# Strassen's seven products in the input projection of a hybrid attention and SSD layer, with convolved columns and tables kept in memory

## Chip, cores and metric
The kernel runs on one core of a Trainium2 chip. The metric is the device time of one execution in microseconds, median over runs. PE is TensorE, DVE is VectorE, ACT is ScalarE, POOL is GpSimd, SP the engine that issues nearly all transfers.

## What is computed
One layer on x (1024 tokens x 1024), float32:

```
u      = x * (1 + scale) + shift              # from c @ w_ada + b_ada
proj   = u @ w_in                             # 1024 x 4304
q_lat, kv_lat, z_attn, xbc, dt_raw, z_ssm = split(proj, (384, 320, 1024, 1536, 16, 1024))
o_attn = mla(rms_norm(q_lat), rms_norm(kv_lat), rope, 8 heads, causal softmax) * silu(z_attn)
xbc    = silu(causal depthwise conv of width 4 over tokens)   # 12 tiles of 128 channels
o_ssm  = SSD in 8 chunks of 128 tokens over 16 heads, gated by silu(z_ssm), rms_norm
out    = layer_norm(2**0.25 * x + gate * (concat(o_attn, o_ssm) @ w_out))
```

## The kernel before
All work is written out for five engine queues, with semaphores between them; each queue runs in program order. Projections are held transposed: a column tile of `w_in` (128 columns) is the stationary side, u (8 tiles of 128 input features x 1024 tokens) the moving one. Each fp32 product is made of three matmuls of fp32r operands, high x high, high x low, low x high (`three`, L753 to L757). High parts are copied by ACT (`high`, L1178 to L1182), low parts are a subtraction by POOL (`split_tile`, L661 to L664), of 128x1024 per tile. A tile is 2 halves of 512 tokens x 8 x 3 = 48 matmuls (`proj_tile`, and `proj_part` at L856 in the chunks).

Order of the work. First the modulation of u; tiles 0 to 5 are the latents (tile 2 holds the keys' rope columns and dt). Tiles 6 to 17 are the 12 tiles that the convolution takes; DVE convolves each in four ops (L1634 to L1637: one tensor_scalar, three scalar_tensor_tensor) and ACT applies silu. The result stays in `cx` (13 x 128 x 1024). Between them DVE makes the gate row, dt and its running sums, the keys' rope and, from the squares of the latents (L1619 to L1625), their norms (sum on PE at L838, reciprocal L1645, scaling L1648).

Then come 8 chunks of SSD. In chunk c, PE runs the 96 matmuls of two gate tiles (`z_attn`, `z_ssm`) as 12 parts of 8, laid between the chunk's own work (`chunk`, L884 to L911): turning of the stage tile `stg` (L893 to L897), two pairs of y rounds (L873, L875), new states (L910). DVE copies `stg` from `cx` (L1752), takes four results out of PSUM (L1718 to L1722), then does four rounds (`ssd_round`: L1689, L1691, four of L1695, L1702, L1706), adds y outputs (L1714), makes `xdte` (L1739) and carries the state (L1745, L1749). The states of chunk c must be summed before the turning of chunk c + 1. ACT does the exponentials (L1276, L1280), silu of the gate tiles (L1272) and the high parts; POOL the skip product `xd` (L686) and two low parts per chunk. SP loads each weight tile when the low part before it on its buffer is done (`load_tile`, L424 to L429), reloads the decay tiles (L456) and stores.

After the chunks come 8 heads of attention, which begin with projection units (from L979 on scores), and the output projection with the layer norm.

## Time and profile before

| | us |
|---|---|
| median of 3 runs | 935.5 |
| lowest, highest | 934.63, 935.82 |
| span of the profiled execution | 932.6 |
| conv tiles 10 to 17 | 145.8 to 233.5 |
| chunks | 233.5 to 468 |
| busy: PE, DVE, ACT, POOL | 898.0, 672.0, 462.3, 216.4 |

The span runs from the first to the last instruction; the time of a run also has what lies around it, and the page gives no total of the profiled execution itself. A row of the timeline has start and duration of a group of instructions; durations of one engine overlap by a pipeline's depth, so rates are read from start to start. A wait is idle time of an engine and what ended it.

### The profile page before, as it was taken

The page shows a single profiled execution, that of the slowest core. Times are in us where ns is not written, and L with a number is a line of the kernel's source. Part 1 is how long each engine was busy: PE and PEld are TensorE (multiplying, and loading weights), DVE is VectorE, ACT ScalarE, POOL GpSimd, SP SyncE. Part 2 cuts the span into 40 slices and gives each one's busy share as a digit, 9 for nine tenths or more (in the row PEclk, how much of TensorE's full clock was granted, in tenths as well). Part 3 has the DMA queues.
Part 4 walks back from the last instruction along what each step waited for, and adds up shares of the span by engine and source line. Part 5 has one row for each costly group of instructions (what it writes and reads, how often), then busy time and mean ns, then how long its engine had stood idle before and what let it go on. Part 6 is the DMA issues. An engine that isn't in the chain of part 4 may idle for free.

```text
span 932.6 us, 13480 instructions
## 1 busy us (share of the span) xinstructions
PE 898.0 (96%) x4737; PEld 747.7 (80%) x4737; DVE 672.0 (72%) x1078; ACT 462.3 (50%) x727; POOL 216.4 (23%) x116
## 2 busy tenths in 40 slices
PE   4999999999999999999989999999999999999995
PEld 3788778788878788877878888888888788888884
DVE  6977489966877677777656766766766758457977
ACT  3654243533544554346457667666675934323421
POOL 1022212322212122121561323413315000002412
PEclk9999999999999999999999999999999999999998
DMA  9973204411234424444660422431422549534611
GB/s 297 320 280 96 63 22 160 112 46 45 66 116 136 140 86 134 135 135 127 178 215 15 147 64 88 147 105 44 146 104 90 181 154 407 194 135 152 204 51 79
DMA packets 110044, 126.27 MB, mean 135 GB/s; under 512 B 10646, under 2 KB 84599, under 8 KB 110007
## 3 DMA queue, kind: packets, MB, share of 16 engines
q1 hardware_dynamic: 109600, 124.95, 41.5%
q10 hardware_dynamic: 406, 0.84, 0.3%
q8 instruction: 22, 0.36, 0.2%
q14 instruction: 16, 0.12, 0.0%
HBM read 93.98 MB, written 27.85 MB: 131 GB/s over the span
## 4 chain that ended last, share of the span: by engine, by line
PE 71%; issue 12%; DVE 6%; SPq 5%; ACT 3%; POOL 1%; DMA 1%; DVEq 0%; ACTq 0%; POOLq 0%
PE bank L856 17%; PE bank L755 13%; PE bank L757 12%; PE bank L756 12%; PE bank L994 3%; SPq L404 2%; PE bank L979 2%; PE bank L873 2%; PE bank L983 2%; PE bank L982 2%; PE bank L980 2%; PE bank L981 2%; POOL wl L664 1%; PE bank L910 1%; PE bank L875 1%
## 5 line engine op out<-in xcount | busy, mean ns | idle before, releaser
L664 POOL TENSOR_TENSOR wl<-wraw,wh 128x1024 fp32r<-128x1024 f32 x31 | 78.1, 2520 | 199.0 <-ACT wh L1182 199.0
L755 PE MATMUL bank<-uh,wh 128*128 128x512 f32 x272 | 107.9, 397 | 2.8 <-DVE ul L1534 2.2
L756 PE MATMUL bank<-ul,wh 128*128 128x512 f32 x272 | 106.1, 390 | 0.0
L757 PE MATMUL bank<-uh,wl 128*128 128x512 f32 x272 | 106.0, 390 | 0.0
L856 PE MATMUL bank<-uh,wh 128*128 128x512 f32 x256 | 102.7, 401 | 0.0
L856 PE MATMUL bank<-ul,wh 128*128 128x512 f32 x256 | 101.2, 395 | 0.0
L755 PE MATMUL bank<-owh,mxh 128*128 128x512 f32 x256 | 100.1, 391 | 0.0
L856 PE MATMUL bank<-uh,wl 128*128 128x512 f32 x256 | 99.9, 390 | 0.0
L757 PE MATMUL bank<-owh,mxl 128*128 128x512 f32 x256 | 99.7, 390 | 0.0
L756 PE MATMUL bank<-owl,mxh 128*128 128x512 f32 x256 | 99.7, 389 | 0.0
L1280 ACT ACTIVATE dec<-dec 128x512 f32<-128x512 f32 x32 | 20.3, 633 | 113.1 <-DVE dec L1695 113.1
L1365 ACT ACTIVATE prob<-bank,small 128x1024 f32<-128x1024 f32 (+3 forms) x64 | 47.5, 743 | 34.2 <-DVE small L1798 34.0
L1840 DVE TENSOR_TENSOR owl<-owr,owh 128x1024 fp32r<-128x1024 f32 x32 | 41.0, 1280 | 32.6 <-ACT owh L1408 32.6
L755 PEld LDWEIGHTS bank<-uh,wh 128*128 128x128 f32 x272 | 51.3, 189 | 15.0 <-DVE ul L1534 3.1
L1811 DVE TENSOR_TENSOR ptl<-bank,pth 128x512 fp32r<-128x512 f32 (+1 forms) x96 | 50.2, 551 | 16.2 <-ACT pth L1384 15.8
L757 PEld LDWEIGHTS bank<-uh,wl 128*128 128x128 f32 x272 | 51.2, 188 | 10.7
L756 PEld LDWEIGHTS bank<-ul,wh 128*128 128x128 f32 x272 | 51.2, 188 | 10.7 <-issue 0.5
L1408 ACT ACTIVATE owh<-owr 128x1024 fp32r<-128x1024 f32 x32 | 33.8, 1057 | 50.9 <-PE bank L757 34.8
L856 PEld LDWEIGHTS bank<-ul,wh 128*128 128x128 f32 x256 | 48.1, 188 | 12.5 <-issue 3.0
L856 PEld LDWEIGHTS bank<-uh,wh 128*128 128x128 f32 x256 | 48.1, 188 | 11.5 <-issue 1.7
L755 PEld LDWEIGHTS bank<-owh,mxh 128*128 128x128 f32 x256 | 48.1, 188 | 10.3 <-DVE mxl L1842 0.3
L757 PEld LDWEIGHTS bank<-owh,mxl 128*128 128x128 f32 x256 | 48.0, 188 | 10.1
(231 smaller groups left out, 2207.7 us busy)
## 6 DMA issues: line engine op xcount, KB each, us to landing
wraw<-in_w_in SPq DMA_DIRECT2D x33, 512.0 KB, 3.7
owr<-in_w_out SPq DMA_DIRECT2D x32, 512.0 KB, 4.6
wada<-in_w_ada SPq DMA_DIRECT2D x16, 512.0 KB, 6.0
dec<-acum_scratch SPq DMA_DIRECT2D x32, 256.0 KB, 3.8
proj_scratch<-ost SPq DMA_DIRECT2D x16, 512.0 KB, 4.7
xin<-in_x SPq DMA_DIRECT2D x8, 512.0 KB, 6.0
cx<-in_w_ada SPq DMA_DIRECT2D x1, 4096.0 KB, 16.7
ssm_scratch<-xd SPq DMA_DIRECT2D x8, 512.0 KB, 5.4
```

Of the source, the lines that this page charges most:

```text
L404: sp.dma_start(wada[:, k % 4, :, part * P:(part + 1) * P], ada[:, :, part, k, :]).then_inc(ada_in[k % 4], 16)
L664: pool.tensor_tensor(wl[:, p], wraw[:, p], wh[:, p].bitcast(F32), ALU.subtract).then_inc(w_split, 1)
L755: pe.matmul(dst, ah, bh, start=start, stop=False)
L756: pe.matmul(dst, ah, bl, start=False, stop=False)
L757: return pe.matmul(dst, al, bh, start=False, stop=stop)
L856: mm = pe.matmul(bk(2 * p + n), a[:, p, k, :], b[:, k, n * HB:(n + 1) * HB], start=(k == 0 and q == 0), stop=(k == KT - 1 and q == 2))
L994: mm = pe.transpose(bk(4 + n % 2)[:, (t - t0) * P:(t - t0 + 1) * P], prob[:, i % 2, t * P:(t + 1) * P], ident[:])
L1280: act.activation(dec[:, r, :], dec[:, r, :], ACT.Exp).then_inc(dec_ready, 1)
L1365: act.activation(prob[:, i % 2, 0:n], score_view(i), ACT.Exp, bias=small[:, 8 + i % 2:9 + i % 2], accum_out=small[:, 12 + i % 2:13 + i % 2 ...
L1408: act.activation(owh[at][:], owr[q][:], ACT.Copy).then_inc(e_hi, 1)
L1811: dve.tensor_tensor(ptl[:, t0:t0 + w, q], bk(4 + n % 2)[:, 0:w * P].rearrange("p (t q) -> p t q", q=P), pth[:, t0:t0 + w, q].bitcast(F32), ...
L1840: dve.tensor_tensor(owl[at][:], owr[q][:], owh[at][:].bitcast(F32), ALU.subtract).then_inc(e_split, 1)
```

## The change
Tiles 0 to 9 stay as they were, with three weight slots for two. The other 24 column tiles, 8 conv tiles and 16 gate tiles, are taken as 12 pairs. A pair is a 2 x 2 block product: two column tiles, two halves of the input features, two halves of the tokens. It is computed with seven products of 4 x 3 matmuls each (Strassen in Winograd's form) for eight. Differences of u are made once: four DVE ops of 128x2048, their high parts by ACT and low parts by POOL. Sums and differences of the weights are made for each pair by POOL: four ops of 128x512, and seven of 128x512 for the low parts, for two of 128x1024. Four products of a pair are copied from PSUM by ACT, three are added by DVE to what was copied; products 0, 2 and 6 share one bank and run on from each other there. The loads of pair q + 1 wait for the last low parts of pair q.

To make room, the convolved tiles are stored to DRAM and each chunk's stage tile is loaded from there (the copy L1752 goes); the rope tables, the keys' rope and the gate row are also stored and loaded again; the product of decay and C replaces the decay in place. A chunk on PE is now product 0, turning, products 1 to 3, y rounds 0 and 1, products 4 and 5, y rounds 2 and 3, product 6, new states. DVE does round 2 ahead of the outputs of rounds 0 and 1.

```diff
+PAIRS = PAIRS_XBC + CHUNKS
+PRODUCT_SLOT = (2, 3, 6, 4, 5, 0, 1)
+PRODUCT_BANK = ("q", "p", "q", "r", "q", "r", "q")
...
+            def load_pair(q):
+                if isinstance(q, int) and q < PAIRS_XBC:
+                    cols = [W_XBC + (LATE + 2 * q + p) * P for p in range(2)]
+                else:
+                    cols = [address(w + (q - PAIRS_XBC) * P) for w in (W_ZATT, W_ZSSM)]
+                src = [w3[:, :, bass.ds(col, P)] for col in cols]
+                for p in range(2):
+                    if isinstance(q, int) and q == 0:
+                        sp.wait_ge(w_split, NORMAL - 1 + p)
+                    else:
+                        sp.wait_ge(pair_split, 7 * q + p - 1)
+                    sp.dma_start(wraw[:, p], src[p]).then_inc(w_in_sem[p], 16)
+
...
+            def load_stage(c):
+                src = scx[bass.ds(address(c), 1)].rearrange("a p j l -> (a p) j l")
+                sp.wait_ge(g_ready, 4 * c)
+                sp.wait_ge(xd_ready, c)
+                sp.dma_start(stg[:], src).then_inc(stg_in, 16)
...
+            def split_pair(q):
+
+                a11, a12, a21, a22, s1, s2 = pair_parts()
+                pool.wait_ge(w_in_sem[0], 16 * q + 80)
+                pool.wait_ge(w_in_sem[1], 16 * q + 96)
+                pool.tensor_tensor(s1, a21, a22, ALU.add).then_inc(pair_sum, 1)
+                pool.wait_ge(pair_sum, 4 * q + 1)
+                pool.tensor_tensor(s2, s1, a11, ALU.subtract).then_inc(pair_sum, 1)
+                split_product(0, q, a11)
+                pool.tensor_tensor(a11, a11, a21, ALU.subtract).then_inc(pair_sum, 1)
+                split_product(1, q, a12)
+                pool.wait_ge(pair_sum, 4 * q + 2)
+                pool.tensor_tensor(a12, a12, s2, ALU.subtract).then_inc(pair_sum, 1)
+                split_product(2, q, s2)
+                split_product(3, q, s1)
+                pool.wait_ge(pair_sum, 4 * q + 3)
+                split_product(4, q, a11)
+                if isinstance(q, int) and q == 0:
+                    split_difference(3)
+                pool.wait_ge(pair_sum, 4 * q + 4)
+                split_product(5, q, a12)
+                split_product(6, q, a22)
...
+            def product(i, q, odd):
+
...
+                    pe.wait_ge(proj_evac, 2 * NORMAL)
+                d = {"q": bk(3) if odd else bk(0), "p": bk(1), "r": bk(2)}[PRODUCT_BANK[i]]
+                at = PRODUCT_SLOT[i]
+                for k in range(4):
+                    hi, lo = {0: (u_half(0, k, 0), u_half(1, k, 0)), 1: (u_half(0, k + 4, 0), u_half(1, k + 4, 0)),
+                              2: (diff_hi[:, 0, k, :], diff_lo[:, k + 4, HB:S]), 3: (diff_hi[:, 1, k, :], diff_lo[:, k, 0:HB]),
+                              4: (diff_hi[:, 2, k, :], diff_lo[:, k, HB:S]), 5: (u_half(0, k + 4, 1), u_half(1, k + 4, 1)),
+                              6: (u_half(0, k, 1), diff_lo[:, k + 4, 0:HB])}[i]
+                    mm = three(d, wh[:, at, k, :], wl[:, at, k, :], hi, lo, k == 0 and i in (0, 1, 3),
+                               k == 3, True)
+                mm.then_inc(prod_ready, 1)
...
+            for q in range(PAIRS_XBC):
+                for i in range(7):
+                    product(i, q, q % 2 == 1)
...
+            def chunk(c, odd, more):
+
+                q = c + PAIRS_XBC
+                first = isinstance(c, int) and c == 0
+                product(0, q, odd)
+                if first:
+                    product(1, q, odd)
+                turn_stage(c)
+                if not first:
+                    product(1, q, odd)
+                product(2, q, odd)
+                product(3, q, odd)
+                if first:
+                    product(4, q, odd)
+                    pe.wait_ge(state_new, 1)
+                y_pair(0, c)
+                if not first:
+                    product(4, q, odd)
+                product(5, q, odd)
+                if first:
+                    product(6, q, odd)
+                y_pair(2, c)
+                if not first:
+                    product(6, q, odd)
+                if more:
+                    new_states(c)
+
+            chunk(0, False, True)
+            with pe.Fori(0, 3) as c2:
+                chunk(2 * c2 + 1, True, True)
+                chunk(2 * c2 + 2, False, True)
+            chunk(CHUNKS - 1, True, False)
...
+            def high_product(i, q):
+
+                if i < 2:
+                    act.wait_ge(w_in_sem[0], 16 * q + 80)
+                elif i < 6:
+                    act.wait_ge(pair_sum, 4 * q + {2: 2, 3: 1, 4: 3, 5: 4}[i])
+                else:
+                    act.wait_ge(w_in_sem[1], 16 * q + 96)
...
+                else:
+                    act.wait_ge(prod_ready, 7 * q + i - 6)
+                part = (wraw[:, 0, 0:4], wraw[:, 0, 4:8], wxy[:, 1], wxy[:, 0], wraw[:, 0, 0:4], wraw[:, 0, 4:8],
+                        wraw[:, 1, 4:8])[i]
+                act.activation(wh[:, PRODUCT_SLOT[i]], part, ACT.Copy).then_inc(pair_high, 1)
...
+            def copy_product(i, q, odd, dst):
+
+                act.wait_ge(prod_ready, 7 * q + i + 1)
...
+            for q in range(PAIRS_XBC):
+                j, odd = LATE + 2 * q, q % 2 == 1
...
+                copy_product(0, q, odd, one[:, halves[0]])
+                high_product(0, q + 1)
+                high_product(1, q + 1)
+                copy_product(2, q, odd, one[:, halves[1]])
+                high_product(2, q + 1)
+                act.wait_ge(conv_done, LATE if q == 0 else j - 2)
+                copy_product(3, q, odd, two[:, halves[1]])
+                high_product(3, q + 1)
+                conv_silu(j - 2)
+                high_product(4, q + 1)
+                conv_silu(j - 1)
...
+                copy_product(6, q, odd, two[:, halves[0]])
...
+            def z_gates(q, c, odd, n):
+
+                if n == 0:
+                    act.wait_ge(prod_added, 3 * q + 3)
+                    act.activation(ost[:, 0, :], ost[:, 0, :], ACT.Silu).then_inc(z_done, 1)
+                    act.activation(ost[:, 1, halves[1]], ost[:, 1, halves[1]], ACT.Silu)
+                else:
+                    act.wait_ge(prod_ready, 7 * q + 7)
+                    act.activation(ost[:, 1, halves[0]], bk(3) if odd else bk(0), ACT.Silu).then_inc(prod_copied, 1)
...
+                if not first:
+                    act.wait_ge(z_out[0], 16 * c)
+                    copy_product(0, q, odd, ost[:, 0, halves[0]])
+                if more and not first:
+                    high_product(0, q + 1)
                 exp_decay(0, c)
-                exp_rows(1, c)
+                exp_rows(2, c)
+                exp_rows(3, c)
                 exp_decay(1, c)
+                if more:
+                    high_product(1, q + 1)
+                else:
+                    act.wait_ge(prod_ready, 7 * PAIRS - 5)
+                    latent_high(0)
+                    latent_high(1)
+                copy_product(2, q, odd, ost[:, 0, halves[1]])
+                if not first:
+                    act.wait_ge(z_out[1], 16 * c)
+                copy_product(3, q, odd, ost[:, 1, halves[1]])
+                if more:
+                    high_product(2, q + 1)
+                    high_product(3, q + 1)
...
+            def add_product(i, q, odd, dst):
+
+                dve.wait_ge(prod_ready, 7 * q + i + 1)
+                dve.wait_ge(prod_copied, 4 * q + {1: 1, 4: 3, 5: 2}[i])
+                src = {1: bk(1), 4: bk(3) if odd else bk(0), 5: bk(2)}[i]
+                return dve.tensor_tensor(dst, src, dst, ALU.add).then_inc(prod_added, 1)
...
+            for q in range(PAIRS_XBC):
+                j, odd = LATE + 2 * q, q % 2 == 1
+                one, two = (conv_in(j + p)[:, 3:3 + S] for p in range(2))
+                add_product(1, q, odd, one[:, halves[0]])
+                if q == 0:
+                    for t in (2, 3, 4, 0, 1):
+                        latent_norm(t)
+                if q == PAIRS_XBC - 1:
+                    dve.wait_ge(prod_added, 3 * q + 1)
+                    conv(j, 0, HB)
+                add_product(4, q, odd, two[:, halves[1]])
+                add_product(5, q, odd, one[:, halves[1]])
+                dve.wait_ge(prod_added, 3 * q + 3)
+                if q == PAIRS_XBC - 1:
+                    dve.wait_ge(prod_copied, 4 * q + 4)
+                    conv(j + 1, 0, P)
+                    conv(j, HB, S)
+                    dve.wait_ge(lat_ready, LAT)
+                    dve.wait_ge(silu_done, LAST_X + 1)
...
+                ssd_round(2, c)
                 y_out_round(0, c)
                 y_out_round(1, c)
-                ssd_round(2, c)
                 ssd_round(3, c)
-                if not more:
...
-                dve.tensor_tensor(xdte[:].rearrange("p (h d) -> p h d", h=16), xdt[:].rearrange("p (h d) -> p h d", h=16),
...
+            def whole_chunk(c, odd, more):
+                q = chunk(c, odd, more)
+                add_product(1, q, odd, ost[:, 0, halves[0]])
+                add_product(5, q, odd, ost[:, 0, halves[1]])
+                chunk_end(c, q, odd, more)
```

## Rows read from the trace of the kernel before

**Rows 1.** The page, part 1: busy us (share of the span), instructions.
```profile
PE 898.0 (96%) x4737; PEld 747.7 (80%) x4737; DVE 672.0 (72%) x1078; ACT 462.3 (50%) x727; POOL 216.4 (23%) x116
```

**Rows 2.** Waits of PE: who was waited for, us in total, times, longest.
```profile
PE bank L774 <- DMA xin<-in_x: 13.7, 2, 9.2
```

**Rows 3.** Busy time by stretch: conv tiles, and six chunks.
```profile
145.80:233.50 87.70, 87.12 (x384) 71.83 (x384) 68.58 (x47) 34.12 (x40) 21.46 (x8) 1.00 0.32 92
262.00:439.60 177.60, 177.60 (x1078) 142.60 (x1077) 128.90 (x265) 85.96 (x116) 39.79 (x18) 1.00 0.42 125
```

**Rows 4.** Timeline of PE around one chunk: start, us, engine, line, op.
```profile
318.03 0.44 PE L873 MATMUL bank<-dec,xdt 128*64 128x128 f32 x4
...
319.93 1.98 PE L910 MATMUL bank<-xdte,bdt 128*128 128x512 f32 x4
...
347.45 0.44 PE L873 MATMUL bank<-dec,xdt 128*64 128x128 f32 x4
```

**Rows 5.** Groups of POOL, shapes apart: busy us, mean ns, idle before.
```profile
L664 POOL TENSOR_TENSOR wl<-wraw,wh 128x1024 fp32r<-128x1024 f32 x31 | 78.1, 2520 | 199.0 <-ACT wh L1182 199.0
...
L686 POOL TENSOR_TENSOR xd<-stg,dsk 128x1024 f32<-128x1024 f32 x7 | 13.3, 1897 | 103.6 <-DMA ssm_scratch<-xd 103.6
...
L693 POOL TENSOR_TENSOR hwl<-hwr,hwh 128x512 fp32r<-128x512 f32 x4 | 5.2, 1288 | 11.8 <-ACT hwh L1324 11.8
```

**Rows 6.** Timeline of DVE, two convolutions.
```profile
174.67 0.80 DVE L1634 TENSOR_SCALAR cx<-xr,colv 128x1024 f32 x1
175.62 2.71 DVE L1636 SCALAR_TENSOR_TENSOR cx<-xr,colv,cx 128x1024 f32 x2
178.48 1.28 DVE L1637 SCALAR_TENSOR_TENSOR cx<-xr,colv,cx 128x1024 f32 x1
...
181.17 4.70 DVE L1636 SCALAR_TENSOR_TENSOR cx<-xr,colv,cx 128x1024 f32 x2
```

**Rows 7.** Timeline of POOL in the same stretch.
```profile
180.96 2.40 POOL L664 TENSOR_TENSOR wl<-wraw,wh 128x1024 fp32r<-128x1024 f32 x1 [7.29 <-ACT wh L1182]
```

**Rows 8.** Timeline of all engines near the end.
```profile
853.74 1.30 POOL L719 TENSOR_TENSOR yn<-yn,lgb 128x512 f32<-128x512 f32 x1 [137.23 <-ACT yn L1499]
...
854.58 1.54 DVE L1840 TENSOR_TENSOR owl<-owr,owh 128x1024 fp32r<-128x1024 f32 x1 [2.26 <-ACT owh L1408]
...
855.12 2.15 POOL L720 TENSOR_TENSOR yn<-yn,lbb 128x512 f32<-128x512 f32 x1
```

**Rows 9.** Timeline of all engines, first rounds of one chunk.
```profile
328.02 1.28 DVE L1722 TENSOR_TENSOR xdt<-bank,bdt 128x512 f32<-128x512 f32 x2
...
328.62 2.39 POOL L664 TENSOR_TENSOR wl<-wraw,wh 128x1024 fp32r<-128x1024 f32 x1
...
329.21 1.81 DVE L1689 TENSOR_TENSOR cdv<-dec,bdt 128x4 f32<-128x4 f32 x1
...
333.50 0.16 DVE L1689 TENSOR_TENSOR cdv<-dec,bdt 128x4 f32<-128x4 f32 x1
...
335.54 0.69 DVE L1706 TENSOR_TENSOR dec<-dec,cbs 128x512 f32<-128x512 f32 x1
```

**Rows 10.** The page, part 6: loads of projection weights, KB each, us to landing.
```profile
wraw<-in_w_in SPq DMA_DIRECT2D x33, 512.0 KB, 3.7
```

**Rows 11.** Timeline of DVE, last op of the latents' squares.
```profile
120.70 1.23 DVE L1625 TENSOR_TENSOR rb<-rb,cx 128x1024 f32<-128x1024 f32 x1
```

**Rows 12.** Groups of DVE, shapes apart: the reciprocal.
```profile
L1645 DVE RECIPROCAL rb<-rb 128x1024 f32<-128x1024 f32 x2 | 13.1, 6553 | 2.3 <-ACT rb L1235 2.3
```

**Rows 13.** Line 838, the latents' sums on PE: duration, first and last start.
```profile
L838 PE MATMUL bank<-rb,ones x8: 591/592/595, 131.3 to 134.3; 128*128 128x512 f32 x8
```

**Rows 14.** Timeline of PE, head units to the first scores.
```profile
468.94 0.47 PE L755 MATMUL bank<-qlh,hwh 128*128 128x512 f32 x1 [0.57 <-issue]
...
482.67 0.47 PE L979 MATMUL bank<-knh,qnh 128*128 128x512 f32 x1 [1.15 <-DVE qr L1789]
```

**Rows 15.** Line 456, reloads of the decay tiles: us to landing.
```profile
DMA to landing us min/median/max: 3.1/3.8/11.9
```

More of the change, by code:

```diff
@@ L874, in y_pair, with turn_stage @@
                         for q in range(2):
-                            mm = pe.matmul(d[q], state[:, own[q]], cts[:, r % 2, of[q]], start=False, stop=True)
+                            mm = pe.matmul(d[q], state[:, own[q]], decays(r)[:, of[q]], start=False, stop=True)
                     mm.then_inc(y_ready, 1)
-            def chunk(c, fills):
-                parts = iter([(p, n, part) for p in range(2) for n in range(2) for part in range(3)])
-                assert sum(fills) == 12
-                def fill(count):
-                    for _ in range(count):
-                        p, n, part = next(parts)
-                        proj_part(p, n, part, 2 * c + 18 + p)
-                fill(fills[0])
-                pe.wait_ge(stage_ready, c + 1)
-                if not isinstance(c, int) or c > 0:
+            def turn_stage(c):
+                pe.wait_ge(stg_in, 16 * c + 32)
+                if isinstance(c, int) and c == 0:
+                    pe.wait_ge(stage_ready, 1)
+                else:
                     pe.wait_ge(state_new, c + 1)
@@ L1259, in _ @@
[L1259 to L1272 removed]
+            high_difference(2)
@@ L1593, in _ @@
             dve.wait_ge(gate_in, 16)
[L1594 removed]
+            for t in range(6):
+                gate_term(t, t)
             dve.wait_ge(consts, 5)
[L1596 to L1598 removed]
+            dve.wait_ge(dt_v, 3)
@@ L1649, in _ @@
                                          ALU.mult, ALU.mult).then_inc(lat_ready, 1)
-            ch.loop(0, 6)
-            with dve.Fori(1, 5) as j2:
-                ch.base, ch.n = ch.start + 6 * (j2 - 1), 0
-                for p in range(2):
-                    j = 2 * j2 + p
-                    conv(j, p, lambda k, j=j: colv[:, bass.ds(j + (C_CONVW + 12 * k), 1)],
-                         colv[:, bass.ds(j + C_CONVB, 1)], cx[:, bass.ds(j, 1), :].rearrange("p a s -> p (a s)"))
-            ch.end(4)
```

899 lines of the change are left out of this document (525 added, 374 removed).

## The prediction

> **What bounds the kernel now.** I read the page's busy shares, then PE's waits, then each engine's timeline in the two stretches that the change rewrites. PE is busy 96% of the span [rows 1], its longest wait in total is the start's 13.7 us for x [rows 2]. The reader should see that an op's booked time is no rate: a 512-column matmul is booked at some 0.39 us, but they overlap, and the conv-tile stretch has 384 of them in 87.12 busy us [rows 3]: **0.227 us each**, 10.9 a tile. In the conv-tile stretch (145.8 to 233.5 us) and in the chunk stretch (262 to 439.6, six chunks) PE has no gap worth the name, while DVE is busy 78% and 73%, POOL 24% and 22% [rows 3]. A chunk takes 347.45 - 318.03 = 29.42 us [rows 4]: 96 x 0.227 = 21.8 of projection, 7.6 of SSD (two pairs of y rounds at 1.9, new states 2.0, and the 1.8 left for turning). Granted clock is 1.00 in both stretches.
>
> **What the change removes.** 12 pairs go from 96 matmuls to 7 x 4 x 3 = 84 of the same shape: 144 x 0.227 = **-32.6 us**, all on the path. A product is 12 matmuls, 2.72 us; a pair 19.0 instead of 21.8; a chunk 26.7.
>
> **What it adds on POOL.** Per pair, two subtractions of 128x1024 (2.5 us each) become four sums and seven subtractions of 128x512. The nearest row for that shape is 1.29 us [rows 5], so 11 x 1.29 = 14.2 for 5.0 us. In a chunk the skip product (1.90) comes on top: 16.1 of 26.7 us. Four subtractions of 128x2048 for the differences of u are added once (twice 2.39, 4.7 each). By its own time POOL fits.
>
> **Why it doesn't fit beside DVE.** Two STTs of a convolution take 2.71 us alone and 4.70 when POOL's 2.40 us subtraction starts with them [rows 6, 7]: DVE waited until POOL was done and then ran at its usual speed. The reverse: the 1.54 us DVE op of [rows 8] began at 854.58, POOL's op of 853.74 ended at 855.04, and 855.04 + 1.08 is its end; POOL's next, issued 855.12, ends 857.27, 1.15 after DVE let go. So ops with two SBUF tensor inputs on DVE and POOL's take turns, one whole instruction at a time, with a POOL turn of 128x512 worth about 1.2 us. Tiny ops wait as well: a 128x4 op took 1.81 us, to 331.02, exactly POOL's end (328.62 + 2.39), against 0.16 in the next round; the ops that read PSUM just before it ran through at their usual 0.64 each [rows 9].
> The Trainium skill (SBUF — State Buffer, "SBUF: two separate sides") states this as an exclusive lock on a shared port pair, held by whichever op starts first for its whole instruction, and not a split of bandwidth. By that rule, the trace agrees (4.70 = 2.71 + 2.0), a short op behind a long one pays the long one's length; by a split of bandwidth the small ops of a round would pay next to nothing, and the sum would stay near -33 us.
>
> **The chunk, step by step** (T=0 is the start of product 0). PE: product 0 to 2.7, turning to 4.5, products 1 to 3 to 12.7, y rounds 0/1, products 4 and 5, y rounds 2/3, product 6, states. DVE: from 4.6 four ops from PSUM (2.0), then rounds of 2.65 us (333.50 to 335.54 + 0.69, less the overlap, in [rows 9]), eight port ops each. With no POOL in the way rounds 0 and 1 end at 11.9, a us before PE asks, and nothing stalls. But the next pair's weights can be loaded only once the last subtractions of the present one are done, at T of 1 to 4, and land 3.7 us later [rows 10]. From T = 5 to 8 on POOL has four ops ready (two sums, the first product's low part, a difference): 4 x 1.2 = 4.8, of which some 4 fall on rounds 0 and 1. Round 1 then ends at 15.3 to 16.2 and PE waits 1.7 to 2.6 us for it. Round 1's exponential also releases ACT's high part of product 1, hence four more POOL ops (product 1, a difference, products 2 and 3) exactly while DVE runs round 2: +4.8 again, round 2 at about 23, the y outputs 0.9, round 3 at 26 to 26.9. PE wanted round 3 one y round after T = 21.7 to 22.6. It gets it 3 to 4 us late; product 6, states follow: **31.8 to 32.7 us a chunk, 32.2**, for 26.7. Bounds: no turn in the way, 26.7; all twelve POOL ops in the way of DVE's chain from new state to new state (turning 1.8, PSUM ops 2.0, rounds 10.6, outputs and xdte 2.8, product 6 and states 4.8, state sum 1.2: 23.2), 38. Seven chunks prepare a next pair: 7 x 5.5 = **+38.5**; the eighth has only its own. The stage copy (1.9) that DVE loses and the three sums from PSUM (3 x 0.69) that it gains cancel, and the latter need no port.
>
> **The conv pairs.** Per pair the port must carry 11 x 1.2 = 13.2 of POOL and two convolutions (0.80 + 3 x 1.28 + gaps = 5.05 each [rows 6]; 3.9 of it port): 21, against PE's 19.0. DVE's own chain is 10.1 + 3 sums 2.1 = 12.2, plus about seven turns waited for, 8.4: **20.6 a pair**. The start is worse. Conv 0 is free once the squares are done (nine ops of 1.23 [rows 11], an estimated start at 103, so 115) and meets the differences of u and one tile's split on POOL (4.7 + 2.4 + 4.7): about 129 instead of 120. ACT stands behind it with silu 0, the roots, the third difference and three high parts, so tile 8 is copied out at about 146. Then conv 2 alternates with pair 0's splits (5 -> 10), the reciprocal takes 6.6 [rows 12], and ACT asks for pair 1's weights before it copies product 2 of pair 0, weights whose load waits for POOL's product 5: pair 0 ends near 184, where 19 us would end it at 165. Three pairs at 20.6 to 21: product 6 of pair 3 ends near 247; by PE alone 145.8 + 4 x 19.04 = 222. That is **+24.5**. Bounds: 0, and +37 (each of the 8 convolutions' port ops behind a POOL op and the latent norms (5 x 1.3) too: 26 a pair for three pairs). Conv 11 and the first stage copy come late to the turning of chunk 0: **+5** (0 to 9).
>
> **At nothing.** The four differences on DVE (9.5 us) move its early chain back; the squares then end at 115 to 117, before PE wants them, a tile (10.9) earlier than its 131.3 of now [rows 13]; if that cover is gone, up to 4 us. Extra issues on SP (12 stores of convolved tiles, 8 stage loads, tables) lie in an in-order queue; the one with a due time is the stage load, released after round 3 (T = 27), due 2.7 us after the next T = 0: 8 us for some 5. Keys' rope reload at the end of the chunks: due after 482.67 - 468.94 = 13.7 us of head units [rows 14], needs about 11; bound +3. gate_b from scratch comes 10 tiles before its use.
>
> **Sum.** -32.6 + 24.5 + 5 + 38.5 + 0.5 = +36 on a span of 932.6: 968.6. The page gives no total time of that execution; the runs (935.5, 934.6 to 935.8) lie 2.9 above the span, so **971 us**.
>
> **Rivals.**
> A, the turns cost nothing (faster). Place: rounds 0 to 3 of each chunk. The port carries 15 us of POOL and some 10 of DVE in 26.7, so it can fit if POOL's ops fall where DVE reads PSUM or waits. For it: 25 < 26.7, and DVE idles 27% now. Against: the four ops after each load and the four after round 1 are released by the very events that release DVE's rounds. It decides if round 1 ends by T = 13.6. Then 935.5 - 32.6 + 0 to 8 of start effects: 903 to 911.
> B, half of it: weights land late enough (T > 12) that only one group of four hits, 29.3 a chunk, and pairs at 19.5: -32.6 + 12 + 2 + 18 = 0, between 915 and 945, either sign.
> C, the forecast: 945 to 1000; high end 34 a chunk and +33 in the conv pairs.
> D, the change doesn't do what it says: the 144 are counted in the diff; what starts behind semaphores lose in the whole conv stretch is 0.6 us now [rows 3], so with seven starts a pair for four D is worth 1 to 5 us on any case.
> E, transfers decide: a stage load of more than 8 us under four neighbours (the slowest reload of a decay tile took 11.9 [rows 15]) would add 4 a chunk, 1000.
>
> **Chances.** C with D and E 0.76, B 0.14, A 0.10. No change means within 0.2%, what a measurement here can tell. Faster: A and 0.09 of B, 0.19; same: 0.02 of B, 0.01 of C, 0.03; slower 0.78. The range leaves A (0.10) and a tail above out: 918 to 1000; C's own range is 945 to 1000.
>
> **What would show it.** In the profile after: POOL's added ops at 1.2 to 2.4 us, DVE's 128x4 and 128x128 ops of rounds 0 and 2 stretched by a us or more each; PE waiting for DVE's `dec` ahead of y rounds 1 and 3, some 5 us a chunk; a chunk of 32 us; the first turning near 257 us instead of 237. Wrong if PE is gapless in the chunks, or if its waits name ACT or a DMA.

## The result, and the profile after

The changed kernel takes **995.3 us** (median of 4 runs, 992.9 to 997.2), the kernel before 935.7: a ratio of **1.0638, 95% interval 1.0620 to 1.0655**. The forecast was 971 us in a range of 918 to 1000, slower at 0.78. Direction and range hold, and the median lies 24 us above the point. The profiled execution has a span of 991.1 us, to be compared with the forecast's 968.6.

The page of the changed kernel, parts 1, 2 and 6, beside [rows 1] and [rows 10]:

```profile
PE 895.7 (90%) x4593; PEld 737.5 (74%) x4593; DVE 759.0 (77%) x1117; ACT 473.5 (48%) x785; POOL 380.6 (38%) x228
...
PEclk9999997999879999999988999999999999999998
...
wraw<-in_w_in SPq DMA_DIRECT2D x33, 512.0 KB, 5.4
```

PE has 144 matmuls less and is as busy as before, 90% of a longer span. POOL grew by 164 us, DVE by 87, and the clock row has sevens and eights. The waits of PE (released by, us in total, times, longest), of which only the second is of the size of [rows 2]:

```profile
PE bank L1078 <- DVE dec L2044: 25.6, 13, 3.2
PE bank L951 <- DMA xin<-in_x: 14.0, 2, 9.3
PE bank L932 <- ACT ost L1440: 9.7, 1, 9.7
PE bank L932 <- ACT xrb L1440: 9.1, 3, 4.8
PE bank L932 <- ACT xra L1440: 6.1, 2, 4.1
PE bank L1091 <- DMA stg<-conv_scratch: 4.9, 1, 4.9
PE bank L932 <- POOL ckl L875: 3.8, 1, 3.8
```

To see where the time went I cut each run at the turnings (PE's eight transposes of the stage, one set a chunk). All from the timelines of PE:

```
run                   first turning   first chunk   a middle chunk (mean of 6)   last turning to end
before                    237.2          29.4               29.4                      489.5
after                     260.6          39.7               32.1                      498.1
forecast                  257            32.2               32.2                      486.2
e1 write only             250.7          35.1               26.9                      501.1
e2 half turns             268.8          42.5               31.4                      497.4
e3 handover               261.4          39.9               32.1                      492.6
e4 chunk0                 261.0          35.1               32.2                      498.5
e5 fill long              249.3          34.0               26.7                      498.9
e6 before, more POOL      239.3          33.8               37.4                      495.3
e7 hold                   260.1          43.4               33.9                      499.2
e8 combined               260.7          35.1               31.3                      491.3
e9 start fill             250.4          40.5               32.3                      497.6
e10 start order           261.5          35.6               31.4                      491.2
e11 stage early           259.9          34.9               31.2                      493.4
e12 no turns              240.0          30.4               26.9                      492.9
```

The forecast's row has the 257 and 32.2 of its text and the rest by difference (its own terms, 237.2 - 4 x 2.72 + 24.5 + 5, give 255.8 for the first turning). The execution of e1 that was profiled is its longest, 950.1 us; its other four lie at 943.1 to 943.8, so its row may be up to 7 us too long in all.

The 22.5 us by which the span misses the forecast are 3.6 up to the first turning, 7.5 in the first chunk and 11.9 behind the last turning, less 0.5 in the middle. The middle chunks are the forecast's. Their mechanism in the changed kernel: VectorE (start, duration), rounds 1 and 2 of a chunk,

```profile
403.50 1.25 DVE L2030 COPY cdv<-lanes 128x4 f32<-128x4 f32 x1
404.67 0.15 DVE L2031 TENSOR_TENSOR cdv<-dec,bdt 128x4 f32<-128x4 f32 x1
404.86 4.21 DVE L2036 SCALAR_TENSOR_TENSOR dec<-dec,bdt,mask_ls 128x128 f32<-128x128 f32 x4
...
409.76 0.69 DVE L2044 TENSOR_TENSOR dec<-dec,cbs 128x512 f32<-128x512 f32 x1
410.37 1.26 DVE L2030 COPY cdv<-lanes 128x4 f32<-128x4 f32 x1
411.55 0.15 DVE L2031 TENSOR_TENSOR cdv<-dec,bdt 128x4 f32<-128x4 f32 x1
411.73 4.10 DVE L2036 SCALAR_TENSOR_TENSOR dec<-dec,bdt,mask_ls 128x128 f32<-128x128 f32 x4
...
418.06 1.14 DVE L2036 SCALAR_TENSOR_TENSOR dec<-dec,bdt,mask_ls 128x128 f32<-128x128 f32 x4
```

GpSimd over the same stretch,

```profile
403.02 1.71 POOL L821 TENSOR_TENSOR wxy<-wraw 128x512 f32<-128x512 f32 x1 [2.98 <-DMA wraw<-in_w_in]
404.81 1.28 POOL L823 TENSOR_TENSOR wxy<-wxy,wraw 128x512 f32<-128x512 f32 x1
406.05 1.34 POOL L814 TENSOR_TENSOR wl<-wraw,wh 128x512 fp32r<-128x512 f32 x1
407.35 1.31 POOL L825 TENSOR_TENSOR wraw<-wraw 128x512 f32<-128x512 f32 x1
```

and PE:

```profile
410.51 0.44 PE L1078 MATMUL bank<-dec,xdt 128*64 128x128 f32 x4 [2.46 <-DVE dec L2044]
...
412.17 0.63 PE L933 MATMUL bank<-diff_lo,wh 128*128 128x512 f32 x1
412.59 0.63 PE L934 MATMUL bank<-diff_hi,wl 128*128 128x512 f32 x1
```

The four mask operations take 4.21 and 4.10 us while GpSimd's groups of four run, 1.14 in round 3 when it is idle; a copy of four columns takes 1.25. PE waits 2.46 us, and the matmuls behind the wait are 0.42 apart instead of 0.23: the granted clock was 0.54 to 0.61 from 411 to 415, that is for most of it the lower of the clock's two levels, 1.2 of 2.4 GHz.

### The profile page after: what moved, and what is told of

Its sections match the earlier page's. It is cut to its first block, busy times and chain, and to the rows that moved or that the text cites. A ratio compares the mean times of both kernels' runs of the same rounds, so it can differ in the third digit from the quotient of the medians.

```text
span 991.1 us, 13509 instructions
## 1 busy us (share of the span) xinstructions
PE 895.7 (90%) x4593; PEld 737.5 (74%) x4593; DVE 759.0 (77%) x1117; ACT 473.5 (48%) x785; POOL 380.6 (38%) x228
## 4 chain that ended last, share of the span: by engine, by line
PE 50%; DVE 25%; issue 6%; ACT 5%; DMA 5%; POOL 5%; SPq 4%; DVEq 0%; ACTq 0%; POOLq 0%
PE bank L932 12%; PE bank L934 12%; PE bank L933 12%; DVE dec L2036 8%; PE bank L1214 3%; ACT dec L1550 2%; SPq L470 2%; DMA wraw<-in_w_in 2%; DVE cdv L2030 2%; PE bank L1199 2%; PE bank L1203 2%; PE bank L1202 2%; PE bank L1200 1%; POOL diff_lo L804 1%; PE bank L1201 1%
## 5 line engine op out<-in xcount | busy, mean ns | idle before, releaser
L932 PE MATMUL bank<-uspan,wh 128*128 128x512 f32 x352 | 145.9, 414 | 8.4 <-ACT xra L1440 2.0
L934 PE MATMUL bank<-uspan,wl 128*128 128x512 f32 x352 | 139.1, 395 | 0.0
L814 POOL TENSOR_TENSOR wl<-wraw,wh 128x512 fp32r<-128x512 f32 x60 | 97.1, 1628 | 76.5 <-ACT wh L1435 76.5
L933 PE MATMUL bank<-uspan,wh 128*128 128x512 f32 x304 | 119.4, 393 | 0.0
L932 PEld LDWEIGHTS bank<-uspan,wh 128*128 128x128 f32 x352 | 67.5, 192 | 27.8 <-issue 11.5
L2036 DVE SCALAR_TENSOR_TENSOR dec<-dec,bdt,mask_ls 128x128 f32<-128x128 f32 x128 | 83.8, 715 | 1.1
L932 PE MATMUL bank<-diff_hi,wh 128*128 128x512 f32 x144 | 63.1, 438 | 21.6 <-ACT ost L1440 9.7
L933 PE MATMUL bank<-diff_lo,wh 128*128 128x512 f32 x192 | 80.7, 420 | 0.0
L934 PEld LDWEIGHTS bank<-uspan,wl 128*128 128x128 f32 x352 | 67.1, 191 | 14.7
L933 PEld LDWEIGHTS bank<-uspan,wh 128*128 128x128 f32 x304 | 57.9, 190 | 13.5 <-issue 2.2
L1658 ACT ACTIVATE prob<-bank,small 128x1024 f32<-128x1024 f32 (+3 forms) x64 | 47.6, 744 | 32.3 <-DVE small L2150 32.1
L1435 ACT ACTIVATE wh<-wraw 128x512 fp32r<-128x512 f32 x60 | 36.2, 623 | 55.4 <-DMA wraw<-in_w_in 40.9
L934 PE MATMUL bank<-diff_hi,wl 128*128 128x512 f32 x144 | 60.6, 421 | 0.0
```

What stands on the lines that cost most here:

```text
L814: pool.tensor_tensor(wl[:, at], part, wh[:, at].bitcast(F32), ALU.subtract).then_inc(pair_split, 1)
L932: pe.matmul(dst, ah, bh, start=start, stop=False, skip_group_check=running)
L933: pe.matmul(dst, ah, bl, start=False, stop=False, skip_group_check=running)
L934: return pe.matmul(dst, al, bh, start=False, stop=stop, skip_group_check=running)
L1435: act.activation(wh[:, PRODUCT_SLOT[i]], part, ACT.Copy).then_inc(pair_high, 1)
L1658: act.activation(prob[:, i % 2, 0:n], score_view(i), ACT.Exp, bias=small[:, 8 + i % 2:9 + i % 2], accum_out=small[:, 12 + i % 2:13 + i % 2 ...
```

## The experiments

T is the prediction's theory that operations of GpSimd and VectorE take turns, for whole instructions. The rivals are named in each text. Ratios are to the kernel before, on the same chip. Medians are of four or five runs, in e5, e7 and e9 of two.

### Turns taken away, the work left as long

e1, in all pairs but the first:

```diff
-                pool.tensor_tensor(dst, a, b, op)
+                pool.tensor_tensor(dst[:, 0, 0:4], a[:, 0, 0:4], b[:, 0, 0:4], op)
+                for k in range(4):
+                    for lo, hi in ((4 if k == 0 else 0, 64), (64, 128)):
+                        ins = pool.memset(dst[:, k, lo:hi].bitcast(F32), 0.01 + 0.01 * k)
```

> The changed kernel, with GpSimd's eleven operations of every pair but the first turned into fills of constants that read nothing from memory (each still begins with a 4-column operation of the old kind, to carry its wait); order, waits and semaphores stay, and the time that GpSimd spends should stay near 1.1 us each. Left out: the real weight sums and low parts of these pairs. Theory T (GpSimd's and VectorE's operations with two memory inputs take turns): the turns are gone, the four mask operations of rounds 1 and 2 fall from 4.2 to 1.1 us, PE's waits for VectorE's `dec` fall from 25.6 us to under 6, a middle chunk goes from 32.0 to 26.7 to 27.5 us, the three pairs after the first from some 22.5 to 19 to 20, the whole from 995 to 935 to 955 us. Theory L (the length and lateness of GpSimd's work and of the loads behind it decide, not the turns): since the work is as long, the chunk stays at 31 to 32 us and the time within 10 us of 995.

943.3 us, ratio 1.0085 (1.0068 to 1.0101): 52 us less than the changed kernel. A middle chunk takes 26.7 us (the mean of 26.9 has one of 27.7), the granted clock is 1.00 over all six. But an operation took 0.88 us on GpSimd, not 1.1, so e5 made it longer, with sixteen fills:

```diff
-                    for lo, hi in ((4 if k == 0 else 0, 64), (64, 128)):
+                    for lo in range(0, 128, 32):
```

> As the run with fills of constants, but in sixteen fills of 32 columns for each of GpSimd's operations in place of eight of 64, so that GpSimd is busy for longer with each (over 1.1 us, beside 0.88 there and 1.28 for the real operation). The same is left out. Theory T (turns): nothing of it takes a turn but the 4-column operations, so a middle chunk stays at 26.7 to 27.0 us and the time within 5 us of that run's 943. Theory L (the length of GpSimd's work decides): the chunk goes back a good part of the way from 26.7 to 32.0, 28.5 us or more, and the time to over 955.

946.4 us, a middle chunk of 26.73, with GpSimd busy for 95.4 us in the six chunks (103.7 in the changed kernel, 73.3 in e1). VectorE and GpSimd in e5:

```profile
396.80 1.04 DVE L2041 COPY cdv<-lanes 128x4 f32<-128x4 f32 x1
...
397.88 1.14 DVE L2047 SCALAR_TENSOR_TENSOR dec<-dec,bdt,mask_ls 128x128 f32<-128x128 f32 x4
```
```profile
396.31 0.63 POOL L814 TENSOR_TENSOR wxy<-wxy,wraw 128x4 f32<-128x4 f32 x1
396.87 0.94 POOL L817 MEMSET wxy<- 128x28 f32 x16
397.77 0.20 POOL L814 TENSOR_TENSOR wl<-wraw,wh 128x4 fp32r<-128x4 f32 x1
397.90 0.94 POOL L817 MEMSET wl<- 128x28 f32 x16
```

The four mask operations run through in 1.14 us beside a fill. Only copies stood, this one until all sixteen fills of 396.87 were done, at 397.81. Theory L is out: what costs the 5.4 us a chunk is what GpSimd reads, not how long or late it works. Nor is it that fills are short: if a mask operation had to wait for single fills of 0.06 us (0.94 / 16), four would show up to 0.2 us, and they took 1.14, as alone.

e9 did the same for the four differences of u at the start:

```diff
-                pool.tensor_tensor(lo, part, hi.bitcast(F32), ALU.subtract).then_inc(diff_split, 1)
+                pool.tensor_tensor(lo[:, 0, 0:4], part[:, 0, 0:4], hi[:, 0, 0:4].bitcast(F32), ALU.subtract)
+                for k in range(4):
+                    for at in range(0, HB, 64):
+                        ins = pool.memset(lo[:, k, (4 if k + at == 0 else at):at + 64].bitcast(F32), 0.001)
```

> The changed kernel, with GpSimd's four 128x2048 low parts of u's differences turned into fills of a constant (each after a 4-column operation of the old kind). Left out: those low parts. Theory T: VectorE's last sum of squares (5.5 us in the changed kernel, 1.2 alone), the 128x3 operation behind it (2.0 us) and conv tile 0's first operation (5.0 us for 0.8) each stood behind one of GpSimd's subtractions; without the two differences there, conv tile 0 ends 7 to 9 us earlier than at 132.3, pair 0's two product copies wait less, the first turning comes at 250 to 256 us instead of 260.6 and the time falls by 5 to 11 us. Rival: ScalarE's order (its copy of conv tile 2 stands behind two high parts and the sum they need) and the two reciprocals set the start; the first turning moves by under 3 us.

984.3 us, first turning 250.4: 11.0 and 10.2 us less, the time at T's upper end. The changed kernel there, VectorE and GpSimd:

```profile
115.53 5.52 DVE L1943 TENSOR_TENSOR rb<-rb,sqs 128x1024 f32<-128x1024 f32 x1
...
121.34 1.95 DVE L1948 TENSOR_SCALAR colv<-colv 128x3 f32<-128x3 f32 x1
123.32 5.02 DVE L1956 TENSOR_SCALAR cvb<-xrb,colv 128x1024 f32<-128x1024 f32 x1
...
136.91 6.55 DVE L1965 RECIPROCAL rb<-rb 128x1024 f32<-128x1024 f32 x1
```
```profile
114.38 5.58 POOL L804 TENSOR_TENSOR diff_lo<-xin,diff_hi 128x2048 fp32r<-128x2048 f32 x1 [12.49 <-ACT diff_hi L1418]
119.92 3.34 POOL L794 TENSOR_TENSOR wl<-wraw,wh 128x1024 fp32r<-128x1024 f32 x1
123.22 4.58 POOL L804 TENSOR_TENSOR diff_lo<-xin,diff_hi 128x2048 fp32r<-128x2048 f32 x1
138.72 4.60 POOL L804 TENSOR_TENSOR diff_lo<-xin,diff_hi 128x2048 fp32r<-128x2048 f32 x1 [10.93 <-ACT diff_hi L1418]
```

The last square waits until 119.96, a three-column operation behind the tile's split, the first convolution's first operation until 127.8. The reciprocal, with one input and at its usual 6.55, waits for nobody and holds up nobody.

### Turns added where there is no Strassen

e6, in the kernel before:

```diff
                 pool.wait_ge(w_hi, tile + 1)
+                for n in range(2):
+                    pool.tensor_tensor(wl[:, p], wraw[:, p], wh[:, p].bitcast(F32), ALU.subtract).then_inc(extra_split, 1)
+                    pool.wait_ge(extra_split, extra + n + 1)
```

> The kernel before, no Strassen in it, with GpSimd's subtraction for each of the 14 tiles of the chunk loop done three times instead of once: four more 128x1024 operations a chunk, 9.6 to 10 us of turns, which puts GpSimd at some 17 us a chunk, what it has in the changed kernel. Theory T: turns of GpSimd (16.7 us) and of VectorE (13 to 15 us) no longer fit into 29.42 us, VectorE's small mask operations stretch by 2.4 us each time, and a chunk grows to 31 to 34 us, 935 to 945 to 965 us, with PE waiting for VectorE. Theory F (the chunk's length in the changed kernel comes from the order of seven products and their semaphores): a chunk stays within 0.5 us of 29.42, and the time within 3 us of 935.

994.5 us, ratio 1.0627 (1.0604 to 1.0649), as large a loss as the change's, with none of its arithmetic. A chunk takes 37.4 us, above T's range: three subtractions stand in a row, and two such groups meet the rounds in each chunk. PE's first wait and one group's cover in e6:

```profile
PE bank L878 <- DVE dec L1711: 33.6, 15, 3.6
```
```profile
366.71 5.54 DVE L1700 SCALAR_TENSOR_TENSOR dec<-dec,bdt,mask_ls 128x128 f32<-128x128 f32 x4
```
```profile
364.26 4.87 POOL L667 TENSOR_TENSOR wl<-wraw,wh 128x1024 fp32r<-128x1024 f32 x2 [7.39 <-ACT wh L1187]
369.21 2.37 POOL L669 TENSOR_TENSOR wl<-wraw,wh 128x1024 fp32r<-128x1024 f32 x1
```

5.54 is 1.14 and some 4.4 of GpSimd's: small operations let it in between them, and the 2.4 us length of a turn is paid about twice. T also left out the clock here. Behind the waits of one chunk, 3.42 us at 373.69 and 1.05 at 376.33, the granted clock was 0.50 or 0.51 from 375 to 381. PE was busy for 4.95 us of these six, so by my estimate half of that, some 2.5 us, is the clock's part of the 8 us that a chunk grew by; the two waits are 4.5.

### Size and place of the turns

e2 cuts each of GpSimd's operations of a pair in two:

```diff
-                pool.tensor_tensor(dst, a, b, op)
+                for k in range(0, 4, 2):
+                    r = slice(k, k + 2)
+                    ins = pool.tensor_tensor(dst[:, r], a[:, r], b[:, r], op)
```

> The changed kernel, with each of GpSimd's eleven 128x512 operations of a pair done as two of 128x256; the same elements, the same result. Theory T (whole-instruction turns): a VectorE operation that is kept waiting waits 0.65 us instead of 1.2, so the four mask operations of rounds 1 and 2 (4.2 us) take 2.5 to 3.2, a middle chunk falls from 32.0 to 29 to 30.5 us, the whole from 995 to 965 to 985 us. Theory S (the two engines share a bandwidth and slow each other in proportion): the number of elements is the same, so nothing falls; with GpSimd's fixed cost per operation it gets 0 to 5 us slower.

1001.2 us, ratio 1.0709: 6 us slower. In the middle chunks it helps, 31.4 for 32.1, less than T said. Round 1 of VectorE in e2:

```profile
412.21 0.70 DVE L2038 COPY cdv<-lanes 128x4 f32<-128x4 f32 x1
...
413.00 3.07 DVE L2044 SCALAR_TENSOR_TENSOR dec<-dec,bdt,mask_ls 128x128 f32<-128x128 f32 x4
416.00 1.22 DVE L2049 TENSOR_TENSOR lanes<-lanes,stg 128x512 f32<-128x512 f32 x1
417.13 1.21 DVE L2052 TENSOR_TENSOR dec<-dec,cbs 128x512 f32<-128x512 f32 x1
```

Each wait is shorter, 0.70 and 3.07 for 1.25 and 4.2, but now the two 128x512 operations wait too, since GpSimd's group, waiting at every second piece, lasts longer. In the conv-tile stretch it costs 8 us up to the first turning. The trace shows longer waits there on both sides, GpSimd's behind the convolution's 1.28 us operations, and VectorE's one-input operation, 0.80 alone, behind a whole row of halves:

```profile
211.21 9.05 POOL L814 TENSOR_TENSOR wl<-wraw,wh 128x256 fp32r<-128x256 f32 x6
...
234.91 4.22 POOL L814 TENSOR_TENSOR wl<-wraw,wh 128x256 fp32r<-128x256 f32 x6
```
```profile
233.27 6.41 DVE L1964 TENSOR_SCALAR cvb<-xrb,colv 128x1024 f32<-128x1024 f32 x1
```

Six halves take 4.22 us when nothing stands in their way, and 9.05 beside a convolution. The operation of 233.27 was not let in at the end of any half before 239.13, so a wait isn't always for one instruction. No run separates the two. T's time (965 to 985) failed, and the time alone would sooner fit S, 0 to 5 us slower. What speaks against S are the rows: with as many elements as before the mask operations fell from 4.21 to 3.07 us.

e7 holds GpSimd's first group back:

```diff
                 pool.wait_ge(w_in_sem[1], 16 * q + 96)
+                if not isinstance(q, int):
+                    pool.wait_ge(g_ready, 4 * (q - PAIRS_XBC) - 2)
```

> The changed kernel, with GpSimd's first four operations for the next pair held in each chunk from the second on until VectorE has finished rounds 0 and 1 of the present chunk. Theory T: round 1 of VectorE falls from 6.9 to 2.7 us and PE's 2.46 us wait ahead of y round 1 goes; the same turns then meet rounds 2 and 3 and xdte, and PE waits there, so a chunk comes to 30.5 to 32.5 us and the time to 985 to 1000. Rival W (the weights' own chain from load to product decides): GpSimd's three us of delay reach PE as waits for a product's weights, a chunk takes 34 us or more, the time over 1005.

1007.9 us, a middle chunk of 33.9, above T's range and below W's. The wait ahead of y round 1 is gone, and PE waits for round 3 instead, in e7:

```profile
427.57 0.69 PE L1080 MATMUL bank<-dec,xdt 128*64 128x128 f32 x4 [3.15 <-DVE dec L2046]
```

The time is in W's range, but not for W's reason: no product waited for weights. What T missed is the clock: the matmuls behind this wait are 0.43 us apart until 433.05. In the changed kernel the same loss behind the wait for round 1 is 8 x 0.2 = 1.6 us, and PE then has round 3 to wait for anyhow, so it costs little; behind the last wait of a chunk nothing takes it up. The granted clock there was 0.50 from 427 to 433, and that this makes up the excess over T is read from these rows, without a run of its own.

### What the forecast had at nothing

e3, SyncE's order at the end of the chunks, and e4, at the start:

```diff
             latent(2)
+            qk_weights(-1)
+            latent(3)
+            latent(4)
             sp.wait_ge(g_ready, 4 * CHUNKS)
...
-            qk_weights(-1)
-            latent(3)
-            latent(4)
```
```diff
+            load_pair(PAIRS_XBC + 1, (0,))
             store_conv(LAST_X)
+            load_pair(PAIRS_XBC + 1, (1,))
             store_conv(LAST_Y)
```

> The changed kernel, with SyncE issuing the first head's query and key weights and the latents 3 and 4 of the attention stage before it waits for the last chunk's rounds and reloads the rope tables, instead of behind those. Theory H (SP's order at the end of the chunks costs what ScalarE's 9.07 us wait for hwr shows): that wait falls under 2 us, PE's 3.82 us wait at 531.7 and part of the low granted clock go, the time falls by 4 to 9 us. Rival: VectorE's late round 3 (its `dec` came 3.2 us late for PE) sets the handover, and the time falls by under 2 us.

> The changed kernel, with the load of the second chunk's weight pair issued half before the store of the last but one convolved tile and half before that of the last one, instead of behind both. Theory Q (ScalarE's in-order queue: its copy for that pair stood 4.38 us waiting for the load, with the chunk's exponentials behind it): that wait goes to under 0.5 us, PE's 9.7 us wait in the first chunk falls to 4 to 6 us, the first chunk from 39.7 to 34 to 36 us, the time falls by 4 to 6 us. Rival: the convolved tiles' stores and the stage's own chain set the first chunk, and the time stays within 1.5 us.

988.6 us (ratio 1.0581, 1.0548 to 1.0615) and 989.2 (1.0581, 1.0563 to 1.0599): 6.7 and 6.1 us less than the changed kernel. ScalarE's copy of the head's weights starts at 523.15 in the changed kernel, after 9.07 us of wait for the load, and in e3 at 514.76 after none; PE's 3.8 us for `ckl` is gone. ScalarE in the changed kernel at the first chunk:

```profile
262.95 0.58 ACT L1440 ACTIVATE ost<-bank 128x512 f32<-128x512 f32 x1
267.91 0.63 ACT L1435 ACTIVATE wh<-wraw 128x512 fp32r<-128x512 f32 x1 [4.38 <-DMA wraw<-in_w_in]
```

The chunk's exponentials stand behind that copy. In e4 it starts at 263.36, and PE's 9.7 us wait is 5.2.

e8 is both with halved turns in the chunks alone, that is with e2's loop under

```diff
+                if isinstance(q, int) and q <= PAIRS_XBC:
+                    return pool.tensor_tensor(dst, a, b, op)
```

> The changed kernel with three edits together: SyncE's order at the handover, the earlier load for the second chunk, and halved turns of GpSimd in the chunks alone (whole ones in the conv-tile stretch, where the run with halves everywhere lost 8 us up to the first turning). If the three are independent: 995.3 - 6.8 - 6.1 and 6 middle chunks of 1.1 us less, 975 us (970 to 980). It would have to reach 935 to beat the kernel before, and no theory here expects that.

977.1 us, ratio 1.0449 (1.0431 to 1.0467), for the 975 of the text: the three add up within 2 us. Of the versions that compute everything none is faster; the two below can't be told from it. e10 moves two instructions of it ahead (they go from their places below):

```diff
+            act.wait_ge(conv_done, 1)
+            evac(8, conv_in(2)[:, 3:3 + S])
             high_difference(2)
```
```diff
+                    if q == 0:
+                        dve.wait_ge(y_out, LATENTS_OUT)
+                        for p in range(2):
+                            ins = dve.memset(xra[:, p, 0:3], 0.0)
                     conv(j)
```

> The combined kernel (977 us) with two more moves in the order of the conv-tile stretch: ScalarE copies conv tile 2 out of its bank before the third difference's high part and the first pair's weights, and VectorE clears the borders of the second pair's buffers before conv tile 4 instead of behind it. In the changed kernel VectorE had nothing for 4.2 us at 143.5 to 147.7, and ScalarE stood 7.6 us for that clearing, PE 4.1. If both were on the path: 3 to 9 us less, 968 to 974. If the turns refill the gap: within 2 us of 977.

977.9 us, no gain. VectorE did begin conv tile 2 4.4 us earlier, at 143.2. But tile 3's first operation, 0.94 us in the changed kernel, now met the last difference. VectorE and GpSimd in e10:

```profile
158.45 5.18 DVE L1974 TENSOR_SCALAR cvb<-xrb,colv 128x1024 f32<-128x1024 f32 x1 [0.83 <-DMA conv_scratch<-cvb]
```
```profile
158.49 4.59 POOL L812 TENSOR_TENSOR diff_lo<-xin,uspan 128x2048 fp32r<-128x2048 f32 x1
```

e11 puts this ahead of the decay tables on SyncE, and leaves two tiles to the later load:

```diff
+            sp.dma_start(stg[:, 0:LAST_X - 2, :], scx[0, :, 0:LAST_X - 2, :]).then_inc(stg_in, 16)
             sp.wait_ge(decay_out, 96)
```

> The kernel of the run before it, with the first chunk's stage load cut in two: the eight oldest convolved tiles are loaded before the decay tables instead of behind them. In the changed kernel PE stood 4.9 us ahead of the first turning for this load, issued 8 us earlier behind four table loads. If the bytes in front of it were the reason: 2 to 5 us less than that kernel. If the last tiles' store and VectorE's chain decide: within 1 us.

977.0 us: 1 us less than e10, inside the intervals (1.0407 to 1.0473 beside 1.0413 to 1.0477). PE's wait for the stage load fell from 5.1 to 3.7 us, and the first turning from 261.5 to 259.9. Inconclusive for the time.

### Everything without the turns

e12 is e1's, e9's, e3's and e4's edits in one kernel.

> The changed kernel with everything together that the runs found: GpSimd's operations of all pairs but the first and its four low parts of u's differences as fills (the same is left out as in those two runs), SyncE's order at the handover, and the earlier load for the second chunk. If the parts add up: 943.3 - 11.0 - 6.8 - 6.1 = 919 us (914 to 926), with first turning near 240 us and chunks of 26.7. That would be under the kernel before, 935, by part of the 32.6 us that the missing 144 matmuls are worth: then the turns are what the change is paid with. Rival (something in the seven products themselves costs time, turns or not): the time stays at 930 or above.

925.2 us, ratio **0.9874, 0.9846 to 0.9902**: 1.3% under the kernel before. It leaves out real sums and low parts, so it is a bound and no version. The first turning came as forecast, at 240.0, a middle chunk at 26.9; the sum missed by 6 us. By stage the parts add better: in the profiled executions e1 is 45.8 us under the changed kernel up to the last turning, e9 10.2 up to the first, e4 4.6 in the first chunk, e3 5.5 behind the last, together 66.1 (69.6 with e5's 49.3 for e1's), and e12 is 66.6 under it. So a good part of the six may lie in the medians: the changed kernel's runs alone spread from 992.9 to 997.2. Waits of PE in e12:

```profile
PE bank L1114 <- DMA stg<-conv_scratch: 5.0, 1, 5.0
PE bank L1101 <- DVE dec L2067: 3.9, 2, 3.3
PE bank L955 <- ACT ost L1463: 2.6, 1, 2.6
```

Of the changed kernel's 25.6 us of waiting for `dec`, 3.3 are left in the last chunk, where GpSimd's low parts of the latents (128x1024, not filled here) take turns as ever.

## Why the prediction was right, and where it missed

**Matmuls removed: right.** With the turns gone a middle chunk is 26.73 us, as against 26.7 in the text, and 29.42 before.

**The mechanism: right, and shown** by e5, e9 and e6 from three sides. The prices of T were right for the chunk as it stands only: e2, e6 and e7 all came out above its ranges. The Trainium skill (SBUF — State Buffer, "Who interferes with whom") states that a VectorE instruction with two inputs in SBUF contends with a GpSimd instruction that reads SBUF, and not with one that only writes. By that rule the trace agrees: 1.14 us beside fills, 4.21 beside subtractions.

**The chunk: right, 32.1 for 32.2, step by step.** With product 0 at 394.3, round 1 ended at T = 16.1 (forecast 15.3 to 16.2), round 2 at 22.9 (about 23), round 3 at 26.3 (26 to 26.9); the first wait was 2.46 (1.7 to 2.6). Two things shifted inside: round 0 ran through and rounds 1 and 2 were hit, and the wait for round 3 was 0.79 us, not 3 to 4. PE had come late to it by itself, at the lower clock. The end of a chunk is set by VectorE's chain, so the missing clock term did no harm here. It was luck of place, as e7 shows.

**The conv pairs: size off by 3.6 us, by 4.8 against the sum's own 255.8.** Conv tile 0 ended at 132.3 (forecast 129), pair 0 near 183 (184), the next three pairs took 22.3 us each (20.6 to 21), from ScalarE's copies of product 6 at 183.3 and 250.3. The clock is in it: after the waits at 156.41 and 169.71 the granted clock was 0.77 from 150 to 160 us and 0.87 from 170 to 180, and the forecast had no term for it. That the turns make up most of this part is shown: the first turning came 34.3 us behind 226.3, what is left of 237.2 without 48 matmuls, for the forecast's 29.5, and 20.6 of them went with the turns (260.6 against 240.0). The 13.7 that are left hold the wait for the stage load (5.0 us), which the text had within "+5"; the rest has no run.

**The first chunk: missed, +7.5.** The step that failed was "extra issues on SP ... the one with a due time is the stage load". The weights' load behind the last two stores was late as well, and the step did not name what stands behind a waiting copy on ScalarE: the exponentials. e4 took 4.6 us of it back; e12, with the turns gone too, came to 30.4.

**The end of the chunks: missed, +11.9.** The step was "keys' rope reload ... bound +3". The keys' reload was indeed harmless, but the tables' six issues stood ahead of the head's weights and two latents: 5.5 us by e3. The rest I read from the trace without a run of its own: the wait ahead of the last y round is 3.24 us (1.04 before), and the granted clock over the ten microseconds that follow is 0.66, in the changed kernel, e3 and e12 alike; before it was 1.00. The ten microseconds in the changed kernel, where the last number but two is the granted clock:

```profile
513.00:523.00 10.00, 8.14 (x36) 6.61 (x37) 4.21 (x9) 0.63 (x1) 0.00 (x0) 0.66 0.70 188
```

The longer wait is 2.2 us of it, and 0.66 over ten microseconds some 3.4 by my estimate (at half rate for 6.8 of the ten). The forecast had no term for either.

**The rivals.** A (the turns cost nothing) is what e12 comes near to, at 925 and not at 903 to 911, and that with the two seams mended. D (a start cost of 1 to 5 us) is bounded by the 26.73 us a chunk: what it adds to 26.7 is lost in the rounding; what it adds in the conv pairs no run separates. E, transfers, did not decide in the middle chunks, though the weights' load did grow from 3.7 to 5.4 us: e5 has the same loads and chunks of 26.73.

**So where did the gain go?** Without turns and with two issue orders mended the arithmetic is worth 11 us of its 32.6. Taken singly the turns cost 52 us (e1) and 11 (e9); together, e12's 70 less the 12.8 of the two orders, 57, nearly the whole loss of 60. And the rest of the 32.6? In the profiled executions e12 lies 24.5 us above the kernel before less 32.6: 13.7 up to the first turning, 3.6 in the first chunk, 1.1 in the six middle ones and 6.1 behind the last turning, where turns of the last chunk are still in it. So the gain is whole in the middle chunks and is lost around them; of this only the 5.0 us wait for the stage load and the 3.3 for `dec` are named by rows, and the rest stays open.

## What to carry to other kernels

Before work is moved from PE to GpSimd, add up the whole-instruction turns of both GpSimd and VectorE (operations with two memory inputs, fast copies and tensor-scalars) over the period, and ask which small operations on the critical chain are released together with a group of GpSimd's. Idle time alone doesn't tell it: in the kernel before GpSimd was idle for 77% of the span and VectorE for 28%. Halving the turns took 0.7 us off a chunk, where VectorE waited with small operations, and added 8 us where the two alternate on long ones. And price a wait of PE with what the clock does behind it, above all for the last wait of a stage. Each load or store put into an in-order queue must be checked for what stands behind the instruction that will wait for it, at the seams between stages first: two such moves gave back 12.8 us of the 60.

## What the runs showed of the hardware that I had not expected

- A wait of PE of 2.46 us was followed by eight matmuls mostly at the lower of two levels, 1.2 GHz (granted clock 0.54 to 0.61 for 4 us, 0.42 us apart instead of 0.23), 1.6 us on top; without waits it was 1.00 over six chunks (e5).
- Four 128x128 operations in a row let GpSimd in between: 4.21 us for 1.14, some 3 us, more than two turns of 1.3 within one group. GpSimd lost next to nothing by it: its operations of 404.81, 406.05 and 407.35 started 1.24 and 1.30 us apart, and one takes 1.28.
- A fill on GpSimd does not hold up operations with two inputs, but it does hold up a copy of four columns (1.04 us for 0.16, e5), and for a row of sixteen fills, not for one.
- The reciprocal (6.55 us) and GpSimd's 4.60 us subtraction ran side by side, each at its usual length.
